# Pooling weights ahead of the x tiles, their scales spread by TensorE, key splits and gathers placed later

### What does this kernel compute?

```python
# layer 0: for each group g of 256 columns, window w in (2, 4, 8, 16)
d[g] = mean of the last w rows of x - x          # sums along the tokens
h    = concat(d[g] @ pool_w[g]) * pool_scale     # pool_w[g]: 256 x 256
x    = layer_norm(ALPHA * x + h); x = layer_norm(ALPHA * x + swiglu(x))
# layer 1
q_lat, q_pe = query(x)                           # per head, rotary part apart
s    = softmax(q_lat . ckv + q_pe . kpe)         # samples: 32 pages of 128 rows, gathered by page_table
o    = s @ ckv; then wv, wo, layer_norm, swiglu, layer_norm
```

### What does the change do?

The first loads are put in another order: the scales come as one row of 4 KB instead of a broadcast to 128 partitions, and two matmuls with a one-row operand spread them into PSUM; the band columns that only the tail uses, and the tail's rows, are loaded after the x tiles. The pooling weights come in two halves with a semaphore each, the loads of x tile 2 and of all later ones wait for the first half, those of x tile 3 and later for the second. The fold works by halves and reads the scales from PSUM; two groups of six matmuls without a use (`keep_busy`) are put around the second tile's first window sum. The load of the mask goes out after `cos_done`. In the query stage the key splits of pairs 1 to 3 stand at units 14, 17 and 18 (ScalarE) and 14 and 17 (VectorE, the fourth pair after the stage). The gathers of pairs 10, 12 and 14 wait for `keys_used`.

```diff
     nt = k.ns + k.nm
     sp.dma_start(k.kept[:, :], k.in_kept).then_inc(s["kept_in"], 16)
     sp.dma_start(k.pages, k.page_table[0, :].partition_broadcast(P)).then_inc(s["kept_in"], 16)
-    sp.dma_start(k.bands[:, :], k.in_bands).then_inc(s["bands_in"], 16)
+    sp.dma_start(k.pool_gain[0:1, :], k.pool_scale[0:1, :]).then_inc(s["kept_in"], 16)
+    sp.dma_start(k.bands[:, 0:MAIN_BANDS], k.in_bands[:, 0:MAIN_BANDS]).then_inc(s["bands_in"], 16)
     sp.dma_start(k.halo[:, :], k.in_halo).then_inc(s["bands_in"], 16)
-    sp.dma_start(k.x_tail[k.ns:nt, :], k.meta_tokens).then_inc(s["bands_in"], 16)
-    sp.dma_start(k.x_tail[0:k.ns, :], k.x_sample[:, 0, :]).then_inc(s["bands_in"], 16)
     x = k.x_prompt[0].rearrange("(t p) d -> p t d", p=P)
+    w = k.pool_w[0].rearrange("g (h p) e -> p (g h) e", p=P)
     for t in range(k.tiles):
+        if t == 2:
+            sp.wait_ge(s["pool_w_in"], 16)
+        if t == 3:
+            sp.wait_ge(s["pool_w_late"], 16)
         sp.dma_start(k.x_main[:, t, :], x[:, t, :]).then_inc(s["x_in%d" % t], 16)
         if t == 0:
-            sp.dma_start(k.pool_raw[:, :, :],
-                         k.pool_w[0].rearrange("g (h p) e -> p (g h) e", p=P)).then_inc(s["pool_w_in"], 16)
-            sp.dma_start(k.pool_gain[:, :], k.pool_scale[0, :].partition_broadcast(P)).then_inc(s["pool_w_in"], 16)
+            sp.dma_start(k.pool_raw[:, 0:4, :], w[:, 0:4, :]).then_inc(s["pool_w_in"], 16)
+            sp.dma_start(k.pool_raw[:, 4:8, :], w[:, 4:8, :]).then_inc(s["pool_w_late"], 16)
+    sp.dma_start(k.bands[:, MAIN_BANDS:], k.in_bands[:, MAIN_BANDS:]).then_inc(s["tail_in"], 16)
+    sp.dma_start(k.x_tail[k.ns:nt, :], k.meta_tokens).then_inc(s["tail_in"], 16)
+    sp.dma_start(k.x_tail[0:k.ns, :], k.x_sample[:, 0, :]).then_inc(s["tail_in"], 16)
     for b in range(k.ns):
         sp.dma_start(k.hist[16 * b:16 * b + 15, :], k.state_pool[0, b]).then_inc(s["hist_in"], 16)
     sp.dma_start(k.hist[15:P:16, :], k.x_sample[:, 0, :]).then_inc(s["hist_in"], 16)
...
 
 def mixer_fold_gain(eng, k):
 
-    chain = Chain(eng, k.s["pool_fold_steps"])
-    eng.wait_ge(k.s["pool_w_in"], 32)
-    for h in range(2):
-        ins = eng.tensor_tensor(k.pool_raw[:, h:k.kc:2, :], k.pool_raw[:, h:k.kc:2, :],
-                                k.pool_gain[:, :].rearrange("p (g e) -> p g e", g=4), ALU.mult)
-        chain.link(ins)
-
-
+    for half in range(2):
+        if half == 0:
+            eng.wait_ge(k.s["gain_spread"], 1)
+        eng.wait_ge(k.s["pool_w_late" if half else "pool_w_in"], 16)
+        w = k.pool_raw[:, 4 * half:4 * half + 4, :].rearrange("p (g h) e -> p g h e", g=2)
+        gain = k.ps[:, GAIN_BANKS[half], :].rearrange("p (g e) -> p g e", g=2).unsqueeze(2).to_broadcast([P, 2, 2, 256])
+        eng.tensor_tensor(w, w, gain, ALU.mult).then_inc(k.s["pool_fold_steps"], 1)
+
+
+MAIN_BANDS = 4 * P + 4 * P
+GAIN_BANKS = (4, 5)
 POOLED_BANKS = (7, 3)
 HALO_BANKS = (0, 1)
 
...
     s, nt = k.s, k.ns + k.nm
     pe.wait_ge(s["warm"], 1)
     keep_busy(pe, k, 30, UNIT_BANKS[1], k.xt_hi[:, 0, :], BANK)
-    pe.wait_ge(s["kept_in"], 32)
-    pe.wait_ge(s["bands_in"], 64)
+    pe.wait_ge(s["kept_in"], 48)
+    for half in range(2):
+        mm = pe.matmul(k.ps[:, GAIN_BANKS[half], :], k.xt_hi[0:1, 0, 0:P].bitcast(F32),
+                       k.pool_gain[0:1, half * BANK:(half + 1) * BANK], start=True, stop=True)
+    mm.then_inc(s["gain_spread"], 1)
+    pe.wait_ge(s["bands_in"], 32)
 
     for half in range(2):
         for j in range(4):
...
             pe.wait_ge(s["x_in%d" % t], 16)
         if half == 0 and t == k.tiles:
             pe.wait_ge(s["hist_in"], 16 * (k.ns + 1))
+            pe.wait_ge(s["tail_in"], 48)
         if n >= 2:
             pe.wait_ge(s["pooled_lo"], n - 1)
         n = P if t < k.tiles else nt
...
 
     def unit(t, e):
         u = 2 * t + e
-        if u == 0:
-            pe.wait_ge(s["pool_w_lo"], 2)
+        if u < 2:
+            if u == 0:
+                keep_busy(pe, k, 6, UNIT_BANKS[2], k.xt_hi[:, 0, :], BANK)
+            pe.wait_ge(s["pool_w_lo"], u + 1)
         pe.wait_ge(s["pooled_lo"], 2 * t + 1 + e)
         pe_unit_free(pe, k, "mix", u)
         for g in (2 * e, 2 * e + 1):
...
 
     pool_half(0, 0)
     pool_half(0, 1)
+    keep_busy(pe, k, 6, UNIT_BANKS[2], k.xt_hi[:, 0, :], BANK)
 
     def units(t):
         for e in range(2):
...
                        k.ps[:, HALO_BANKS[half], :].rearrange("p (j n) -> p j n", j=4), ACT.Copy).then_inc(s["halo_kept"], 1)
     pooled(0)
     for n in range(2):
-        act.wait_ge(s["pool_fold_steps"], 2)
+        act.wait_ge(s["pool_fold_steps"], n + 1)
         hi_part(act, k.pool_hi[:, 4 * n:4 * n + 4, :], k.pool_raw[:, 4 * n:4 * n + 4, :]).then_inc(s["pool_w_hi"], 1)
     weights = first_weights(k, act, 0, True)
 
...
             sp.wait_ge(s["lat_unit_done"], latent_tasks(k))
             sp.wait_ge(s["w_used"], 3)
             sp.wait_ge(s["own_x"], 1)
-            sp.dma_start(k.mask, k.in_mask).then_inc(s["mask_in"], 16)
             for i in range(8, 10):
                 stream_load(sp, k, i)
+    sp.wait_ge(s["cos_done"], 1)
+    sp.dma_start(k.mask, k.in_mask).then_inc(s["mask_in"], 16)
 
 
 def latent_pe(pe, k):
...
         if n == ROPE_UNITS:
             swap(dve, k, (0, 1))
             rotate()
-        if n in (ROTATE_AT + 1, ROTATE_AT + 4):
-            keys_lo(dve, k, (n - ROTATE_AT - 1) // 3)
+        if n == ROTATE_AT + 1:
+            keys_lo(dve, k, 0)
+        if n in KEYS_AT[0:2]:
+            keys_lo(dve, k, 1 + KEYS_AT.index(n))
         if n in (ROTATE_AT + 3, ROTATE_AT + 5):
             rotary_parts((n - ROTATE_AT - 3) // 2)
         if n in (ROTATE_AT + 7, ROTATE_AT + 9):
...
 
 
 ROTATE_AT = 5
+KEYS_AT = (14, 17, 18)
 
 
 def query_act(act, k):
...
             for par in range(2):
                 for half in range(2):
                     hi_part(act, k.q_s[64 * half:64 * half + 64, 2, par:8:2], k.rot[64 * par:64 * par + 64, :, P]).then_inc(s["qp_hi"], 1)
-        if n == ROTATE_AT + 3:
-            keys_hi(act, k, 1)
-        if n in (ROTATE_AT + 7, ROTATE_AT + 11):
-            keys_hi(act, k, 2 + (n - ROTATE_AT - 7) // 4)
+        if n in KEYS_AT:
+            keys_hi(act, k, 1 + KEYS_AT.index(n))
 
 
 
...
         dve.wait_ge(s["smp_part"], ROUNDS)
         dve.tensor_scalar(row, row, k.smp_inv[0:heads, 0:1], None, ALU.mult).then_inc(s["smp_scaled"], 1)
 
-    for w in range(2, ROUND_PAIRS[1]):
+    for w in range(1 + len(KEYS_AT[0:2]), ROUND_PAIRS[1]):
         keys_lo(dve, k, w)
     for it in range(heads + 2):
         h = it - 1
...
             pool.wait_ge(s["new_score"], 1)
         if w >= RAW_RING:
             pool.wait_ge(s["values_used"], w - RAW_RING + 1)
+        if w in PACED:
+            pool.wait_ge(s["keys_used"], w - 3)
         gather_pair(pool, k, w)
 
 
 EARLY_PAIRS = ROUND_PAIRS[1]
+PACED = (10, 12, 14)
 
 
 def gather_pair(pool, k, w):
```

More of the change, by code:

```diff
@@ L154, in __init__ @@
         self.reused.update({"w_in%d" % (FIRST_TAIL_SLOT + i): (name, ffn[name]) for i, name in enumerate(ended)})
-        self.reused.update(lat_out0=("hist_in", 16 * (samples + 1)), lat_out1=("pool_w_in", 32), lat_out2=("bands_in", 64),
-                           mask_in=("kept_in", 32), s_done=("pooled", 2 * rows), exp_done=("pooled_hi", 2 * rows),
+        self.reused.update(lat_out0=("hist_in", 16 * (samples + 1)), lat_out1=("pool_w_in", 16), lat_out2=("bands_in", 32),
+                           mask_in=("kept_in", 48), s_done=("pooled", 2 * rows), exp_done=("pooled_hi", 2 * rows),
                            max_done=("pooled_lo", 2 * rows), inv=("pool_w_lo", 2),
@@ L3089, in page_rows_dve @@
     o = KEPT.at["row"][0]
-    dve.wait_ge(k.s["kept_in"], 32)
+    dve.wait_ge(k.s["kept_in"], 48)
     dve.tensor_scalar(k.page_rows, k.pages, float(P), k.kept[:, o:o + 1], ALU.mult, ALU.add).then_inc(k.s["page_rows"], 1)
```

### What did one profiled run look like?

One profiled execution on the slowest core, in us unless ns is written; L12 is line 12 of the kernel. 1 busy time (PEld: TensorE's weight loads), 2 busy tenths in 40 slices (PEclk: granted clock), 3 DMA queues, 4 the chain that ended last, 5 costly groups with the idle time before them and its releaser, 6 DMA issues.

```text
span 1136.1 us, 18828 instructions; the slowest of 8 cores (1126.3 to 1136.1 us)
## 1 busy us (share of the span) xinstructions
PE 1081.4 (95%) x7606; PEld 1010.5 (89%) x7606; DVE 795.3 (70%) x1292; ACT 451.7 (40%) x696; POOL 253.2 (22%) x254
## 2 busy tenths in 40 slices
PE   6999999999999999999999999999987999799995
PEld 5998999999999999999777887777886898799995
DVE  2797977647656666765654576699676787799853
ACT  2453422223132232233253343342355775576641
POOL 0573135232232332332000000002464400000000
PEclk8989999999999999999999999999999999899998
DMA  8323056375266347338699767430356603678851
GB/s 255 108 95 129 1 169 194 101 214 168 77 184 193 98 138 214 99 116 250 191 304 293 237 208 230 149 93 1 129 172 215 197 18 123 211 255 275 273 180 19
DMA packets 105301, 186.74 MB, mean 164 GB/s; under 512 B 8624, under 2 KB 58184, under 8 KB 102392
## 3 DMA queue, kind: packets, MB, share of 16 engines
q1 hardware_dynamic: 102656, 175.06, 50.1%
q0 software_dynamic: 2560, 10.49, 2.9%
HBM read 147.73 MB, written 38.34 MB: 164 GB/s over the span
## 4 chain that ended last, share of the span: by engine, by line
PE 73%; DVE 14%; DMA 5%; issue 3%; ACT 3%; POOL 1%; SPq 1%; another core or an unknown queue 0%; ACTq 0%; DVEq 0%; POOLq 0%
PE ps L213 18%; PE ps L215 18%; PE ps L214 17%; PE ps L2350 6%; PE ps L2351 6%; DVE split L206 4%; DMA plain<-w_down 2%; DVE late L206 1%; DMA plain<-pool_scale 1%; ACT split L201 1%; PE ps L645 1%; DVE plain L1132 1%; DMA late<-in_pages,page_rows 1%; ACT late L201 1%; PE ps L2683 1%
## 5 line engine op out<-in xcount | busy, mean ns | idle before, releaser
L213 PE MATMUL ps<-split 128*128 128x262 f32 (+6 forms) x1652 | 513.8, 311 | 9.4 <-DVE split L206 6.6
L215 PE MATMUL ps<-split 128*128 128x262 f32 (+6 forms) x1652 | 510.8, 309 | 0.0
L214 PE MATMUL ps<-split 128*128 128x262 f32 (+6 forms) x1652 | 509.7, 309 | 0.0
L213 PEld LDWEIGHTS ps<-split 128*128 128x128 f32 x1652 | 313.8, 190 | 26.9 <-DVE split L206 8.4
L214 PEld LDWEIGHTS ps<-split 128*128 128x128 f32 x1652 | 313.6, 190 | 12.8
L215 PEld LDWEIGHTS ps<-split 128*128 128x128 f32 x1652 | 313.0, 189 | 13.2
L201 ACT ACTIVATE split<-plain 128x1024 fp32r<-128x1024 f32 (+5 forms) x176 | 173.4, 996 | 326.9 <-PE ps L215 86.8
L206 DVE TENSOR_TENSOR split<-plain,split 128x1024 fp32r<-128x1024 f32 (+4 forms) x175 | 207.3, 1196 | 82.1 <-ACT split L201 80.7
L2350 PE MATMUL ps<-late,late 128*128 128x260 f32 x608 | 150.4, 288 | 6.1 <-DVE late L3253 5.0
L2351 PE MATMUL ps<-late,late 128*128 128x260 f32 x608 | 148.2, 286 | 0.0
L206 DVE TENSOR_TENSOR late<-late,late 128x130 fp32r<-128x130 f32 (+4 forms) x158 | 129.9, 835 | 11.9 <-ACT late L201 7.3
(11 more groups left out here) (243 smaller groups left out, 1270.0 us busy)
## 6 DMA issues: line engine op xcount, KB each, us to landing
late<-in_stream SPq DMA_DIRECT2D x86, 512.0 KB, 5.4
plain<-h_ops SPq DMA_DIRECT2D x77, 256.0 KB, 4.9
plain<-w_gate SPq DMA_DIRECT2D x22, 512.0 KB, 6.5
plain<-w_up SPq DMA_DIRECT2D x22, 512.0 KB, 6.4
h_ops<-plain SPq DMA_DIRECT2D x11, 1024.0 KB, 10.5
plain<-w_down SPq DMA_DIRECT2D x11, 1024.0 KB, 14.0
d_ops<-plain SPq DMA_DIRECT2D x11, 1024.0 KB, 11.9
plain<-d_ops SPq DMA_DIRECT2D x44, 256.0 KB, 4.3
```

The source lines that it names most:

```text
L213: pe.matmul(out, still[0], moving[0], start=start, stop=False)
L214: pe.matmul(out, still[0], moving[1], start=False, stop=False)
L215: return pe.matmul(out, still[1], moving[0], start=False, stop=stop)
```

### How fast was the old version?

| what | value |
|---|---|
| time, median of 3 | 1143.16 us (1141.94 to 1146.19) |
| the profiled execution's own time | 1138.07 us |
| its span, slowest core (core 0) | 1136.1 us; all cores 1126.3 to 1136.1 |
| granted TensorE clock, mean of each core | 0.978 to 0.985 |
| busy: PE, DVE, ACT, POOL | 95%, 70%, 40%, 22% |
| chain that ended last: PE, DVE, DMA, issue, ACT | 73%, 14%, 5%, 3%, 3% |

### Faster or slower?

Faster: a run takes 0.82% less time than it did.

| what | before | after |
|---|---|---|
| time, median of 6 executions each | 1142.55 us (1139.0 to 1146.19) | 1133.76 us (1129.06 to 1135.79) |
| ratio, with its 95% interval | | 0.9918 (0.9890 to 0.9946) |
| the profiled execution's own time | 1138.07 us | 1134.87 us |
| its span, slowest core | 1136.1 us (core 0) | 1132.9 us (core 3) |
| spans of the 8 cores, mean | 1132.3 us | 1127.9 us |

The account below looks back on a forecast made before the run. TensorE, 95% busy, was taken to bound nearly the whole kernel. From 1143.2 us, 5.5 us for the start and 2.5 us for the query stage were subtracted, giving 1135.2 us, between 1130.0 and 1141.5.

Parts of the forecast that it names:

- The pooling weights land at 13 to 15 us: Mixer start: with 2.6 to 3.2 MB queued up to the last weight, it lands at about 13 to 15 us.
- The first product near 20.8 us, 5 us earlier: Mixer start: after tile 0's split ends near 17 us, folds and splits let the first product start near 20.8 us.
- The fillers, 0.5 us by the clock: Mixer start: filler matmuls keep the granted clock higher than the 0.50 seen after idling, estimated at 0.5 us.
- 5.5 us carried to the end at TensorE's own pace: From the first product on, tiles follow at TensorE's pace, so the start's 5.5 us reach the kernel's end.
- The query stage, 2.5 us: Query stage: moving key splits removes most of a 3.78 us TensorE wait; later splits before page scores leave 2.5 us.
- The paced gathers, nothing: Paced gathers: they go out two rounds ahead of use, so they change the time by nothing.
- the way to slower, 26 us by late gathers: Three paced rounds each wait out a landing like 8.82 us, adding 26.5 us: 1161.7 us; slower by over 0.5%, chance 0.08.

Follow-up runs that it names:

- the mixer's part alone: The changed kernel's new loads, scales, weight halves and fillers, with mask, key splits and gathers as in the kernel before; ratio 1.0058 (0.9985 to 1.0130) to before.
- layer 1's part alone: The kernel before plus only the later mask load, key splits at units 14, 17 and 18 and paced gathers; ratio 0.9983 (0.9929 to 1.0037).

### Why was the prediction right, and which steps were not?

The sum was 1135.2 us, measured were 1133.76 us. The main cause of the gain is that TensorE keeps its full clock in the mixer from 20 us through 78 us. Before, the clock fell to 0.50 near 20 us in all 8 cores, again near 70 us in five and from 76.7 us in a sixth. Two things together keep it up: pooling weights that land before the engines need them, and two groups of six filler matmuls. With the weights' order alone the mixer's last window sum came 2.0 us earlier, with 36 fillers alone 0.8 us, with both 5.1 us (means of 8 cores, 73.4 us before). The 0.8 us count against fillers that were too many: they held the first product back by 1.2 us in the mean. In the whole change the last window sum came 5.5 us earlier, 2.4 by the earlier first product and 3.1 by the faster stretch behind it.

A second, smaller cause is the query stage. In the pair of profiles 2.8 us of the lead are left when layer 1 begins, and the query stage and the attention add 2.2. By the spans of the cores that kept their clock (mean granted clock of 0.97 or more) the mixer's part alone is worth 5.5 us (1132.7 to 1127.2, standard error 1.1) and layer 1's part alone 2.9 us (to 1129.8, error 0.6). The sum of 8.4 lies near the 8.8 us of the times, but by the same measure the whole change, from another session, is worth 6.5 us (to 1126.2, error 0.7), so the division is a rough one.

- **The pooling weights land at 13 to 15 us: right.** SyncE waited 7.8 and 1.2 us for the two halves, behind an issue at 4.75 us, which is about 13 and 15 us.
- **The first product near 20.8 us, 5 us earlier: missed.** It came at 22.6 us in the mean of the cores, 2.4 us earlier (25.0 before; the core of the page, at 25.9, was a late one). Spreading the scales took TensorE 1.98 us instead of the 1 us booked, and it stands ahead of the window sums, so that the splits of tile 0 ended at 18.05 us instead of near 17; four cores reached the first product at 21.4 to 21.9 us. In the other four the granted clock was 0.79 between 12 and 20 us, and their first product came at 23.3 to 23.8 us.
- **The fillers, 0.5 us by the clock: the term that was mis-sized.** Without them the changed kernel's first product did not move, but TensorE idled 3.20 us ahead of it instead of 0.95. The clock fell again, not only for the first tiles but also around 70 us, to 0.50 in all 8 cores, and the last window sum of the tail came 3.7 us later, 2.0 of these behind the eighth tile. The prediction knew only the first fall; the second lies outside the rows that it read. The Trainium skill ("TensorE: Matmul & The Clock Gate", Part 1) says that half rate is the default of TensorE's clock and that activity releases it. By that rule TensorE's idle time of 6.32 us up to 21.02 us in the kernel before gives the first fall, and the trace agrees, with 0.50 from 20 to 26 us. The second fall came in that kernel after TensorE had been busy 31.47 of 32 us, with the clock at 1.00, and there the measurement decides.
- **5.5 us carried to the end at TensorE's own pace: right in size, by luck, and not in its way.** A first product 5 us earlier and 0.5 us by the clock were booked; it was 2.4 and 3.1 us at the mixer's last window sum, and that the two make 5.5 again is luck. The lead was 6.0 us at the last gate and up products of layer 0 (539.8 to 533.8 us). When the norm behind layer 0 begins, 2.8 us of it are left in the pair of profiles: between the two, TensorE waits for weights of the down product. The chain of the kernel after there, core 0:

```profile
541.09 7.69 DMA plain<-w_down
...
552.23 9.20 DMA plain<-w_down
...
564.16 8.38 DMA plain<-w_down
...
575.26 5.42 DMA plain<-w_down
```

  and of the kernel before:

```profile
558.70 7.83 DMA plain<-w_down
...
569.42 7.88 DMA plain<-w_down
...
580.03 6.06 DMA plain<-w_down
```

  and the wait that this leaves on TensorE in the slowest core after (line waited for: us, times, longest):

```profile
PE ps L213 <- ACT plain L1441: 4.3, 1, 4.3
```

  The stretch took 173.9 us in the mean before and 177.1 after, but 176.3 us in six cores with layer 1's part alone, which reach it no earlier than before, and 174.9 us in two cores with the mixer's part alone, which reach it 4.2 us earlier. So part of the lead can be lost there; that the earlier start loses it was not shown.
- **The query stage, 2.5 us: right.** TensorE's stop behind the key split (3.78 us on core 0) went, and the later splits of the page pairs cost a wait ahead of the first page scores, as forecast; 1.7 us were left in the query stage (12.3 to 10.6 us), 2.2 us with the attention behind it.
- **The paced gathers, nothing; and the way to slower, 26 us by late gathers: right that it did not come.** TensorE's one new wait ahead of page scores is that of the first ones, 1.1 to 2.3 us in all 8 cores; no later one is over 0.25 us. The pacing was not run alone, nor was the mask's later load.

Three things stay open. How the 8.8 us divide on the slowest core is not settled, and in the mean of the cores that kept their clock only within the errors above. How much of the mixer's gain at the end the fillers carry is not settled either. The whole change without them ended at 1131.6 us in those cores, hardly ahead of before (1132.7) and 4.4 us behind the mixer's part with them (1127.2); but the weights' order alone, without layer 1's part, ended at 1128.4 us, in four cores only. And the whole change was timed in one session; in the next one its two halves showed no gain by their times (1.0058 and 0.9983 of before, both intervals across 1), and the whole was not run there.

### What carries over to other kernels?

Read the granted clock over the whole length of a stage before pricing an idle stretch: here 2.0 of the 3.7 us that fillers at 20 us brought came from a fall of the clock that stayed away 45 us later. Twelve filler matmuls were worth 3.7 us where earlier loads had left them a short gap to fill. Thirty-six in a long wait for a load were worth 0.8 us, as in six of eight cores they outlasted the wait and held the first product back by 0.8 to 2.0 us: look at what the engine would have started when the last filler ends. A small broadcast that moves from the DMA queue to an engine has its price on that engine, ahead of all that the engine does next.

### What did the hardware show that was not expected?

TensorE's clock fell near 66 to 70 us while the engine was busy (3.97 of 4 us), and it stayed at 1.00 in the kernel after at the same times, where TensorE was busy 2.84 of 4 us and already 7.9 us further in its work. Whether it fell there went with what the start had been: of the five kernels with the earlier weights, the clock was 0.50 to 0.54 from 70 to 74 us in all 16 cores of the two without fillers, and 1.00 in all 24 cores of the three with them (one of these fell to 0.50 later, from 74.0 to 77.4 us). That the clock held in the first tiles is not enough: with the fillers alone it held from 20 to 26 us in six cores, and fell between 66 and 78 us in four of these. What in the start decides this the runs do not tell.

Two float32 matmuls with one row of weights and 512 columns each (four records in the trace) took 1.98 us, about as long as the eight of 128x128 that followed (16 records, 2.05 us). A fold that reads the scales from PSUM took 2.34 us for both halves, not more than the 2.48 us from SBUF.
